# Splitting even attention's weights at other places: VectorE's second half inside the chunk that uses it, its first half behind the fourth unit

## The chip, the cores and the metric

The kernel runs on one core of a Trainium2 chip. The metric is the device time of one execution in microseconds (us). Three executions of the kernel before gave 1086.23, 1086.35 and 1087.93 us, so the median is 1086.35 us.

## The reference

Two model blocks run one after the other on 256 tokens of width 1024, in float32. The second block puts 16 learned tokens ahead of them (272 rows) and has two layers; the first of these has the "even" mixer, the only place that the change touches:

```python
proj = h @ w_in
qa, ka, va, qb, kb, vb, fb = jnp.split(proj, offs, axis=-1)
# differential attention: 4 heads, two maps each
s_a = einsum('bhmqd,bhmkd->bhmqk', qa_i, ka) * scale_a - slopes * dist
p_a = softmax(where(chunk_vis, s_a, -inf))
o_a = einsum('bhqk,bhkd->bhqd', p_a[:, :, 0] - lam * p_a[:, :, 1], va)
# forgetting attention: 8 heads
s_b = einsum('bhqd,bhkd->bhqk', qb_i, kb) * scale_b + cq_i - cum_f
o_b = einsum('bhqk,bhkd->bhqd', softmax(where(frame_vis, s_b, -inf)), vb)
```

A normalization of `o_a`, an output projection and a feed-forward part follow. The change alters no value, only when parts of the weights are prepared.

## The kernel before, in words

**Products with split weights.** Each large product is computed from high and low parts. A weight chunk (2048 columns of 128 rows, 1 MB) is loaded into `raw`; ScalarE copies it, rounded, into `whi` (line 861), VectorE subtracts to get `wlo` (line 1407), both in two halves of 1024 columns. TensorE then does three matmuls per step (lines 2074 to 2076): high by high, high by low, low by high. `raw`, `whi` and `wlo` have two slots, used in turn. SP's load of a chunk (line 506) waits until the chunk two before it has been split wholly. ScalarE's copy waits for the load and for TensorE to have ended the chunk two before. TensorE waits for the first half split at the first step of a chunk and for the second half at its middle (`qkv_products`).

**The stretch of the change.** The projection of the even mixer has twelve chunks. The first four run alone. The other eight (chunks 0 to 7 here: two of values, four of queries and keys for the forgetting heads, two of values) run with attention units mixed in. A unit is one head's map over one tile of query rows; units 0 to 23 are differential, from 24 on forgetting. `WITH` (line 106) gives chunks 0 to 5 four units each, chunk 6 three (24 to 26) and chunk 7 four (27 to 30). The rest follow alone. TensorE has 16 steps in a chunk and issues a unit's part after a quarter (in chunk 6 a third) of them: the scores of the next unit, the transposes of probabilities four units back, the value product five units back. So the last unit's part lies at the chunk's very end.

**What a unit asks of the others.** VectorE takes the row maximum of the unit's scores (line 1815) and normalizes the unit before it (lines 1823 to 1829). ScalarE does the exponential (line 1220), evicts transposes four units back (line 1234) and the value product five units back (line 1244). Behind chunks 2 to 5 (`holds_qk`), in the chunk that follows, ScalarE also evicts the high part of queries or keys in the second unit (line 1183), and VectorE subtracts their low part behind the second and third units (lines 1777 and 1779); GpSimd copies query rows to the other half of the partitions.

**The order of the work** is written out by hand: each engine has its own loop over chunks and units (ScalarE lines 1256 to 1265, VectorE 1859 to 1870, TensorE 2544 and on), and works through it in order. The places of the copies and splits for the next chunk are constants (lines 113 and 114): a number k means "behind the chunk's unit k", counted from 0. `HI_AT` and `LO_AT` hold behind value chunks, `QK_HI_AT` and `QK_LO_AT` behind query and key chunks; a place past the chunk's last unit is moved to that unit.

In chunks 3 to 6, ScalarE's queue is: unit 0; unit 1 with the two high evictions; first copy; unit 2; second copy; unit 3. VectorE's is: units 0 and 1, first low part, unit 2, second low part, first half split, unit 3, second half split. In chunk 6, which has no unit 3, both splits stand behind unit 2.

Of the kernel before, what the change touches and what calls it, by code (L numbers as in the profile page):

```python
# [66 lines left out]
C0, P0, E0, PER = {}, {}, {}, {}  # L67
# [38 lines left out]
WITH = [range(4 * c, 4 * c + 4) for c in range(6)] + [range(24, 27), range(27, 31)]  # L106
# [4 lines left out]
TURN_AT, TILES_BEHIND = 1, 1  # L111

HI_AT, LO_AT = (0, 1), (1, 2)
QK_LOW_AT, QK_HI_AT, QK_LO_AT = (1, 2), (1, 2), (2, 3)


def holds_qk(c):

    return 2 <= c < 6
# [28 lines left out]
def wait(eng, sem, value):  # L148

    if not isinstance(value, int) or value > 0:  # L150
        eng.wait_ge(sem, value)
# [49 lines left out]
def build(nc, a, out):  # L201
    with ExitStack() as ctx:
# [645 lines left out]
        def _(act):  # L848
# [14 lines left out]
            def split_at(c, halves=(0, 1)):  # L863
                if c < CHUNKS:
                    split_hi(c % 2, c // 2, CHUNK_END[c - 2] if c >= 2 else 0, halves)
# [215 lines left out]
            for k in range(KD):  # L1081
# [5 lines left out]
                if k in (3, 5):  # L1087
                    c = C0["gate_up"] + 2
# [71 lines left out]
            for j in range(4):  # L1160
                p = P0["ple_gate"] + j
                act.wait_ge(mm_done, E0["ple_gate"] + j + 1)
                for m in range(2):
                    k = 2 * j + m
# [5 lines left out]
                for m in range(2):  # L1170
                    k = 2 * j + m
# [4 lines left out]
            def qk_high(c, turn, chunk, tiles=(0, 1)):  # L1176

                act.wait_ge(mm_done, CHUNK_END[chunk])
                for m in tiles:
                    s0 = 8 * turn + 2 * (2 * (c % 2) + m)  # L1180
                    for half in range(2):
                        r = slice(64 * half, 64 * half + 64)
                        ins = A((qs if c % 4 < 2 else ks)[r, s0 + half, :], ps[2 * (c % 2) + m][r, 0:N2], ACT.Copy)
                    ins.then_inc(qk_hi, 1)
# [71 lines left out]
            for c in range(8):  # L1256
                for k, i in enumerate(WITH[c]):
                    if k == 1 and holds_qk(c - 1):
                        even_unit(i, lambda: qk_high(c + 1, 1, C0["even_v0"] + c - 1, (0,)))
                        qk_high(c + 1, 1, C0["even_v0"] + c - 1, (1,))  # L1260
                    else:
                        even_unit(i)
                    for half in range(2):
                        if c >= 1 and k == (QK_HI_AT if holds_qk(c - 1) else HI_AT)[half]:
                            split_at(C0["even_v0"] + c + 1, (half,))
            for i in range(ALONE, len(UNITS) + V_LAG):
                even_unit(i)
# [113 lines left out]
            for j in range(14):  # L1381
                split_at(C0["ffn_down1"] + j + 2)
                if 2 <= j < 6:
                    act.wait_ge(h_turned, 1)
                    t, half = j // 2 - 1, j % 2
# [8 lines left out]
        def _(dve):  # L1394
# [8 lines left out]
            def split_lo(c, slot, halves=(0, 1)):  # L1403

                for s in halves:
                    dve.wait_ge(w_hi_ready, 2 * c + s + 1)
                    V.tensor_tensor(w_half(wlo, c, s), raw_half(raw, c, s), f32(w_half(whi, c, s)), ALU.subtract).then_inc(w_lo_ready, 1)  # L1407

            def split_at(c, halves=(0, 1)):
                if c == C0["gate_up"]:  # L1410
                    split_aside(c, fw_hi, fw_lo, halves)
                elif c < CHUNKS:
                    split_lo(c, c % 2, halves)

            def split_aside(c, hi, lo, halves):

                for s in halves:
                    dve.wait_ge(w_hi_ready, 2 * c + s + 1)
                    V.tensor_tensor(lo[:, s * 1024:s * 1024 + 1024], raw[:, c % 2, s * 1024:s * 1024 + 1024],
                                    f32(hi[:, s * 1024:s * 1024 + 1024]), ALU.subtract).then_inc(w_lo_ready, 1)  # L1420
# [346 lines left out]
            def qk_low(c, turn, tiles=(0, 1)):  # L1767

                for m in tiles:
                    n = 2 * (c % 2) + m  # L1770
                    s0 = 8 * turn + 2 * n
                    bank = ps[2 * (c % 2) + m]
                    dve.wait_ge(qk_hi, 8 * turn + 2 * (c % 4) + m + 1)
                    for half in range(2):
                        r, other = (slice(64 * k, 64 * k + 64) for k in (half, 1 - half))
                        if c % 4 < 2:
                            ins = V.tensor_tensor(ql(s0 + half)[r], bank[r, 0:N2], f32(qs[r, s0 + half, :]), ALU.subtract)
                        else:
                            ins = V.tensor_tensor(ks[other, s0 + half, :], bank[r, 0:N2], f32(ks[r, s0 + half, :]), ALU.subtract)
                    ins.then_inc(qk_ready, 1)  # L1780
# [24 lines left out]
            def even_unit(i):  # L1805
                forget_gates(i)
                diff_norm(i - NORM)
                if i < len(UNITS):
                    t, diff, hd, m = UNITS[i]
                    n, w = TOK[t][1], SEEN[t]  # L1810
                    dve.wait_ge(u_s_done, i + 1)
                    wait(dve, u_exp, i - 1)
                    mask = alibi[0:n, hd, t, 0:w] if diff else mask2[0:n, t, 0:w]

                    V.tensor_tensor_reduce(s2[0:n, i % 2, 0:w], ps[score_bank(i)][0:n, 0:w], mask, -SC2, 3.0e38,
                                           ALU.add, ALU.min, small[0:n, i, 1:2]).then_inc(u_max, 1)
                if 1 <= i <= len(UNITS):
                    u = i - 1
                    t, diff, hd, m = UNITS[u]
                    n, w = TOK[t][1], SEEN[t]  # L1820
                    pu, inv = p2[u % P2][0:n, 0:w], small[0:n, u, 3:4]
                    dve.wait_ge(u_exp, u + 1)
                    link(V.reciprocal(inv, small[0:n, u, 2:3]))
                    if diff and m == 1:
                        link(V.tensor_tensor(inv, inv, neg_lam[0:n, :], ALU.mult))
                        dve.wait_ge(u_alone, ORDER[u] + 1)
                        V.scalar_tensor_tensor(pu, pu, inv, p2[(u - 1) % P2][0:n, 0:w], ALU.mult, ALU.add).then_inc(u_pn, 1)
                    else:
                        V.tensor_scalar(pu, pu, inv, None, ALU.mult).then_inc(u_alone if diff else u_pn, 1)
# [11 lines left out]
            def evacuate(c, tiles=(0, 1)):  # L1841

                if holds_qk(c):
                    qk_low(c + 2, 1, tiles)
                else:
                    v = VALUE_CHUNKS.index(c)
                    dve.wait_ge(mm_done, CHUNK_END[C0["even_v0"] + c])
                    wait(dve, even_v_turned, v)
                    for m in range(2):
                        V.tensor_copy(tb[:, m, :], ps[2 * (c % 2) + m][:, 0:N2]).then_inc(even_v_out, 1)  # L1850

            def even_value_tiles(c):

                v = VALUE_CHUNKS.index(c)
                dve.wait_ge(even_v_turned, v + 1)
                for t, (q0, n) in enumerate(TOK):
                    V.tensor_copy(ve[0:n, t, 256 * v:256 * v + 256], ps[2 * (c % 2) + t // 2][0:n, 256 * (t % 2):256 * (t % 2) + 256]).then_inc(ve_ready, 1)

            for c in range(8):
                for k, i in enumerate(WITH[c]):  # L1860
                    if k == 0 and c - 1 in VALUE_CHUNKS:
                        evacuate(c - 1)
                    if k == TURN_AT + TILES_BEHIND and c - 1 in VALUE_CHUNKS:
                        even_value_tiles(c - 1)
                    even_unit(i)
                    if k in QK_LOW_AT and holds_qk(c - 1):
                        evacuate(c - 1, (QK_LOW_AT.index(k),))
                    for half in range(2):
                        if c >= 1 and k == min((QK_LO_AT if holds_qk(c - 1) else LO_AT)[half], len(WITH[c]) - 1):
                            split_at(C0["even_v0"] + c + 1, (half,))  # L1870
            evacuate(7)
            for i in range(ALONE, len(UNITS) + V_LAG):
# [89 lines left out]
            def ret_decay(hd):  # L1962
                for st in range(3):
                    _, sn, t0 = KEYS[st]
                    u = 3 * hd + st
                    dve.wait_ge(rs_done, u + 1)
                    if st == 0 and hd >= 2:
                        dve.wait_ge(ro_done, 4 * (hd - 1))
                    V.tensor_tensor(rs[0:sn, hd % 2, st, t0:N2], ps[4 + u % 2][0:sn, t0:N2], decay[0:sn, hd, st, t0:N2], ALU.mult).then_inc(rs_ready, 1)
# [796 lines left out]
```

## Time and profile before

| | |
|---|---|
| median of three executions | 1086.35 us |
| the profiled execution, its own time | 1086.85 us |
| its span, first to last instruction | 1085.0 us |
| TensorE busy | 1069.5 us (99%) |
| VectorE busy | 779.5 us (72%) |
| ScalarE busy | 612.1 us (56%) |
| GpSimd busy | 340.3 us (31%) |
| chunks 3 to 7 of the even mixer begin at | 399.91, 408.25, 416.58, 424.58, 433.05 us |

All times within an execution count from the span's start. In the rows, PE is TensorE, DVE is VectorE, ACT is ScalarE, POOL is GpSimd and SPq is the queue from which SyncE issues transfers. A row of the timeline gives the start, the duration, the engine, the line of the kernel, the operation with its output and inputs, and a count where equal neighbours are merged; in brackets stands the idle time of the engine just before, with what ended it. Matmuls overlap, so the distance between starts tells more than their durations.

### The profile page before, as it was taken

The page shows a single profiled execution, that of the slowest core. Times are in us where ns is not written, and L with a number is a line of the kernel's source. Part 1 is how long each engine was busy: PE and PEld are TensorE (multiplying, and loading weights), DVE is VectorE, ACT ScalarE, POOL GpSimd, SP SyncE. Part 2 cuts the span into 40 slices and gives each one's busy share as a digit, 9 for nine tenths or more (in the row PEclk, how much of TensorE's full clock was granted, in tenths as well). Part 3 has the DMA queues.
Part 4 walks back from the last instruction along what each step waited for, and adds up shares of the span by engine and source line. Part 5 has one row for each costly group of instructions (what it writes and reads, how often), then busy time and mean ns, then how long its engine had stood idle before and what let it go on. Part 6 is the DMA issues. An engine that isn't in the chain of part 4 may idle for free.

```text
span 1085.0 us, 21658 instructions
## 1 busy us (share of the span) xinstructions
PE 1069.5 (99%) x8609; PEld 1032.4 (95%) x8609; DVE 779.5 (72%) x1398; ACT 612.1 (56%) x1143; POOL 340.3 (31%) x382
## 2 busy tenths in 40 slices
PE   9999999999999999999999999999999999999997
PEld 8977999999999999999999999999999999999886
DVE  5877589887669788868887554795566567887355
ACT  5657566556546657765656443674336546665432
POOL 3102423334412402246666111200034345665000
PEclk9999999999999999999999999999999999999999
DMA  8463448775565623235545555655405656555552
GB/s 238 128 204 120 118 128 220 207 204 166 182 217 162 215 90 118 79 102 175 191 157 186 174 181 183 228 165 189 156 1 194 195 176 229 180 193 180 194 191 95
DMA packets 196311, 182.10 MB, mean 168 GB/s; under 512 B 7120, under 2 KB 185715, under 8 KB 196083
## 3 DMA queue, kind: packets, MB, share of 16 engines
q1 hardware_dynamic: 195235, 175.74, 51.9%
q0 software_dynamic: 976, 4.99, 1.3%
q8 instruction: 68, 1.11, 0.4%
q14 instruction: 32, 0.26, 0.1%
HBM read 177.33 MB, written 1.05 MB: 164 GB/s over the span
## 4 chain that ended last, share of the span: by engine, by line
PE 89%; DVE 4%; ACT 3%; issue 2%; DMA 1%; POOL 0%; SPq 0%; DVEq 0%; ACTq 0%; POOLq 0%
PE ps L2074 24%; PE ps L2075 24%; PE ps L2076 24%; PE ps L2686 3%; PE ps L2685 3%; PE ps L2684 3%; DVE wlo L1407 2%; PE ps L2651 1%; PE ps L2251 1%; PE ps L2519 1%; DMA raw<-w_ffn_down 1%; ACT whi L861 1%; PE ps L2629 1%; PE ps L2600 0%; PE ps L2286 0%
## 5 line engine op out<-in xcount | busy, mean ns | idle before, releaser
L1407 DVE TENSOR_TENSOR wlo<-raw,whi 128x1024 fp32r<-128x1024 f32 x316 | 394.8, 1286 | 160.7 <-ACT whi L861 159.7
L861 ACT ACTIVATE whi<-raw 128x1024 fp32r<-128x1024 f32 x315 | 317.4, 1051 | 185.6 <-PE ps L2076 124.1
L2074 PE MATMUL ps<-xh,whi 128*128 128x256 f32 (+1 forms) x880 | 247.7, 281 | 1.1 <-DVE xl L1454 0.7
L2076 PE MATMUL ps<-xh,wlo 128*128 128x256 f32 (+1 forms) x880 | 245.1, 279 | 0.0
L2075 PE MATMUL ps<-xl,whi 128*128 128x256 f32 (+1 forms) x880 | 245.1, 278 | 0.0
L2074 PE MATMUL ps<-xrh,whi 128*128 128x274 f32 (+2 forms) x832 | 240.4, 289 | 0.9 <-DVE wlo L1407 0.8
L2076 PE MATMUL ps<-xrh,wlo 128*128 128x274 f32 (+2 forms) x832 | 237.6, 286 | 0.0
L2075 PE MATMUL ps<-xrl,whi 128*128 128x274 f32 (+2 forms) x832 | 237.6, 286 | 0.0
L2074 PEld LDWEIGHTS ps<-xh,whi 128*128 128x128 f32 x880 | 165.4, 188 | 2.5 <-DVE xl L1454 0.9
L2075 PEld LDWEIGHTS ps<-xl,whi 128*128 128x128 f32 x880 | 165.4, 188 | 0.1
L2076 PEld LDWEIGHTS ps<-xh,wlo 128*128 128x128 f32 x880 | 165.3, 188 | 0.0
L2074 PEld LDWEIGHTS ps<-xrh,whi 128*128 128x128 f32 x832 | 158.0, 190 | 2.0 <-issue 1.9
L2075 PEld LDWEIGHTS ps<-xrl,whi 128*128 128x128 f32 x832 | 158.0, 190 | 0.1
L2076 PEld LDWEIGHTS ps<-xrh,wlo 128*128 128x128 f32 x832 | 157.9, 190 | 0.0
L803 POOL TENSOR_TENSOR fa<-ra 128x272 f32<-128x272 f32 (+1 forms) x64 | 70.1, 1114 | 70.0 <-ACT ra L1303 70.0
L2076 PE MATMUL ps<-f0h,wlo 128*128 128x272 f32 x256 | 73.3, 287 | 0.0
L2074 PE MATMUL ps<-f0h,whi 128*128 128x272 f32 x256 | 73.3, 287 | 0.0
L2075 PE MATMUL ps<-f0l,whi 128*128 128x272 f32 x256 | 73.3, 286 | 0.0
L668 POOL TENSOR_TENSOR acc<-acc,sq 128x256 f32<-128x256 f32 (+1 forms) x46 | 53.8, 1170 | 36.5 <-ACT sq L903 25.7
L1896 DVE SCALAR_TENSOR_TENSOR ta<-mu,ps 128x272 f32<-128x272 f32 (+1 forms) x80 | 35.7, 487 | 24.1 <-PE ps L2076 24.1
L2684 PE MATMUL ps<-whi,fh 128*128 128x512 f32 (+1 forms) x136 | 51.3, 377 | 0.0
L2686 PE MATMUL ps<-wlo,fh 128*128 128x512 f32 (+1 forms) x136 | 51.2, 377 | 0.0
(390 smaller groups left out, 2083.3 us busy)
## 6 DMA issues: line engine op xcount, KB each, us to landing
raw<-ffn_w SPq DMA_DIRECT2D x128, 512.0 KB, 4.5
raw<-ret_w_in SPq DMA_DIRECT2D x48, 512.0 KB, 4.5
raw<-even_w_in SPq DMA_DIRECT2D x24, 512.0 KB, 4.7
raw<-w_ffn_gate SPq DMA_DIRECT2D x22, 512.0 KB, 4.1
raw<-w_ffn_up SPq DMA_DIRECT2D x22, 512.0 KB, 5.4
raw<-w_ffn_down SPq DMA_DIRECT2D x16, 512.0 KB, 4.5
raw<-ret_w_out SPq DMA_DIRECT2D x16, 512.0 KB, 4.5
raw<-w_in SPq DMA_DIRECT2D x11, 512.0 KB, 5.3
```

The lines of the kernel that those rows point to most:

```text
L668: nc.gpsimd.tensor_tensor(acc2[:, cols], acc2[:, cols], sq[:, k % 2, cols], ALU.add).then_inc(acc_ready, 1)
L803: nc.gpsimd.tensor_tensor(fa[:, u, cols], ra[:, u, cols], ra[:, u, cols], ALU.mult).then_inc(f_mul, 1)
L861: A(w_half(whi, 2 * use + slot, s), raw_half(raw, 2 * use + slot, s), ACT.Copy).then_inc(w_hi_ready, 1)
L1407: V.tensor_tensor(w_half(wlo, c, s), raw_half(raw, c, s), f32(w_half(whi, c, s)), ALU.subtract).then_inc(w_lo_ready, 1)
L1896: V.scalar_tensor_tensor(ta[:, m, cols], mu[:, cols], ps[bank + m][:, w:w + 1], ps[bank + m][:, 0:w], ALU.mult, ALU.add).then_inc(raw_sub, 1)
L2074: T.matmul(dst, w[0], x[0], start=first, stop=False)
L2075: T.matmul(dst, w[0], x[1], start=False, stop=False)
L2076: return T.matmul(dst, w[1], x[0], start=False, stop=last)
L2251: ins = T.matmul(ps[7 - m % 2][32 * g:32 * g + 32, 0:N1], diag[m][:, TS * g + i, :], taps_in[:, m, g, TG * i:TG * i + N1], start=i == 0, s ...
L2684: T.matmul(dst, f1h[:, kt, at_t], w[0], start=first, stop=False)
L2685: T.matmul(dst, f1l[:, kt, at_t], w[0], start=False, stop=False)
L2686: ins = T.matmul(dst, f1h[:, kt, at_t], w[1], start=False, stop=kt == FT2 - 1)
```

## The change

The constant for ScalarE's copies behind query and key chunks goes from the second and third units to the third and fourth (in chunk 6 both fall on its third and last unit). VectorE's first half split goes behind the fourth unit (in chunk 6 behind the third), and its second half split into the next chunk, behind that chunk's first unit. Chunks 4 to 7 are prepared in this way; the others keep their places.

```diff
--- before.py
+++ after.py
@@ -111,7 +111,7 @@
 TURN_AT, TILES_BEHIND = 1, 1
 
 HI_AT, LO_AT = (0, 1), (1, 2)
-QK_LOW_AT, QK_HI_AT, QK_LO_AT = (1, 2), (1, 2), (2, 3)
+QK_LOW_AT, QK_HI_AT, QK_LO_AT = (1, 2), (2, 3), 3
 
 
 def holds_qk(c):
@@ -1261,7 +1261,7 @@
                     else:
                         even_unit(i)
                     for half in range(2):
-                        if c >= 1 and k == (QK_HI_AT if holds_qk(c - 1) else HI_AT)[half]:
+                        if c >= 1 and k == min((QK_HI_AT if holds_qk(c - 1) else HI_AT)[half], len(WITH[c]) - 1):
                             split_at(C0["even_v0"] + c + 1, (half,))
             for i in range(ALONE, len(UNITS) + V_LAG):
                 even_unit(i)
@@ -1865,8 +1865,12 @@
                     even_unit(i)
                     if k in QK_LOW_AT and holds_qk(c - 1):
                         evacuate(c - 1, (QK_LOW_AT.index(k),))
+                    if k == 0 and holds_qk(c - 2):
+                        split_at(C0["even_v0"] + c, (1,))
+                    if k == min(QK_LO_AT, len(WITH[c]) - 1) and holds_qk(c - 1):
+                        split_at(C0["even_v0"] + c + 1, (0,))
                     for half in range(2):
-                        if c >= 1 and k == min((QK_LO_AT if holds_qk(c - 1) else LO_AT)[half], len(WITH[c]) - 1):
+                        if c >= 1 and k == LO_AT[half] and not holds_qk(c - 1):
                             split_at(C0["even_v0"] + c + 1, (half,))
             evacuate(7)
             for i in range(ALONE, len(UNITS) + V_LAG):
```

## Rows read from the trace of the kernel before

**Rows 1.** The page: TensorE's busy time and share; granted clock in 40 slices.
```profile
PE 1069.5 (99%) x8609; PEld 1032.4 (95%) x8609; DVE 779.5 (72%) x1398; ACT 612.1 (56%) x1143; POOL 340.3 (31%) x382
...
PEclk9999999999999999999999999999999999999999
```

**Rows 2.** The page: the chain of waits that ended last, by engine.
```profile
PE 89%; DVE 4%; ACT 3%; issue 2%; DMA 1%; POOL 0%; SPq 0%; DVEq 0%; ACTq 0%; POOLq 0%
```

**Rows 3.** TensorE's waits from 400 to 470 us: total, times, longest.
```profile
PE ps L2074 <- DVE wlo L1407: 0.8, 2, 0.7
```

**Rows 4.** Timeline of TensorE: first matmuls of chunks 4 to 7; chunk 5's second half.
```profile
408.25 0.36 PE L2074 MATMUL ps<-xrh,whi 128*128 128x272 f32 x1
...
416.58 0.36 PE L2074 MATMUL ps<-xrh,whi 128*128 128x272 f32 x1 [0.18 <-DVE wlo L1407]
...
420.42 0.37 PE L2074 MATMUL ps<-xrh,whi 128*128 128x272 f32 x1
...
424.58 0.36 PE L2074 MATMUL ps<-xrh,whi 128*128 128x272 f32 x1
...
433.05 0.36 PE L2074 MATMUL ps<-xrh,whi 128*128 128x272 f32 x1 [0.66 <-DVE wlo L1407]
```

**Rows 5.** Timeline of VectorE: splits for chunks 5 and 7; a unit between.
```profile
415.21 1.23 DVE L1407 TENSOR_TENSOR wlo<-raw,whi 128x1024 fp32r<-128x1024 f32 x1
...
416.46 0.24 DVE L1815 CUSTOM_DVE_ANT_0 ta<-ps,alibi 80x80 f32<-80x80 f32 x1
...
417.16 1.21 DVE L1407 TENSOR_TENSOR wlo<-raw,whi 128x1024 fp32r<-128x1024 f32 x1
...
431.68 1.23 DVE L1407 TENSOR_TENSOR wlo<-raw,whi 128x1024 fp32r<-128x1024 f32 x1
```

**Rows 6.** Timeline of ScalarE: evictions of value products, and weight copies.
```profile
402.52 0.22 ACT L1244 ACTIVATE e_mem<-ps 128x64 f32<-128x64 f32 x1 [1.59 <-PE ps L2519]
...
405.58 1.06 ACT L861 ACTIVATE whi<-raw 128x1024 fp32r<-128x1024 f32 x1
...
430.55 1.06 ACT L861 ACTIVATE whi<-raw 128x1024 fp32r<-128x1024 f32 x1
...
432.43 0.24 ACT L1244 ACTIVATE e_mem<-ps 128x80 f32<-128x80 f32 x1 [0.31 <-PE ps L2519]
...
432.56 1.05 ACT L861 ACTIVATE whi<-raw 128x1024 fp32r<-128x1024 f32 x1
```

**Rows 7.** Timeline of TensorE: value products (L2519), and matmuls that follow one.
```profile
402.29 0.37 PE L2074 MATMUL ps<-xrh,whi 128*128 128x272 f32 x1
...
405.99 0.62 PE L2519 MATMUL ps<-e_mem,ve 128*128 128x128 f32 x4
406.37 0.37 PE L2074 MATMUL ps<-xrh,whi 128*128 128x272 f32 x1
...
413.86 0.69 PE L2519 MATMUL ps<-e_mem,ve 128*128 128x128 f32 x4
414.31 0.37 PE L2074 MATMUL ps<-xrh,whi 128*128 128x272 f32 x1
...
422.09 0.43 PE L2519 MATMUL ps<-sq,ve 128*128 128x80 f32 x2
422.31 0.38 PE L2074 MATMUL ps<-xrh,whi 128*128 128x272 f32 x1
...
432.05 0.34 PE L2519 MATMUL ps<-e_mem,ve 128*128 128x80 f32 x2
```

**Rows 8.** Transfers issued from 395 to 440 us: KB each, median us to landing.
```profile
raw<-even_w_in SPq DMA_DIRECT2D x6, 512.0 KB, 4.3
```

**Rows 9.** Timeline of GpSimd: its copy of query rows.
```profile
412.39 0.41 POOL L756 CAST qs<-qs 64x272 fp32r<-64x272 f32 x1 [3.54 <-ACT qs L1183]
```

**Rows 10.** Busy time by stretch: engines in rows 1's order, clock, DMA share, GB/s.
```profile
455.00:467.00 12.00, 11.07 (x102) 10.19 (x100) 7.83 (x39) 10.45 (x49) 5.29 (x8) 1.00 0.01 3
...
1080.00:1085.00 5.00, 0.00 (x0) 0.00 (x0) 2.59 (x4) 0.25 (x2) 0.00 (x0) 0.60 0.30 115
```

## The prediction, made before the changed kernel was seen

> **What bounds the kernel now.** The table of engines comes first: TensorE is busy for 1069.5 of 1085.0 us, and its granted clock is full in every slice [rows 1]. The chain of waits says the same: 89% of it is TensorE and 4% VectorE [rows 2]. So a change can win at most the few microseconds in which TensorE waits, and a stall added to its queue is paid in full. Next, TensorE's waits between 400 and 470 us, the stretch of the change: the longest entry is VectorE's weight split (line 1407), 0.8 us in two waits [rows 3]. The timeline shows where they are: at the first matmul of chunks 5 and 7. The four chunks in question start at 408.25, 416.58, 424.58 and 433.05 [rows 4]; call these S4 to S7. The next view is VectorE's queue [rows 5]. The first half of chunk 5's low weights begins at 415.21 and takes 1.23, so it ends at 416.44, and chunk 5 starts 0.14 later. For chunk 7 it is 431.68 plus 1.23, so 432.91, and again TensorE starts 0.14 later. **TensorE already starts these chunks on the end of the first half split**, and the change puts that half later. ScalarE's queue [rows 6] shows what comes ahead of the split: the high-weight copy of 1.06 us, at 405.58 for chunk 4 and at 430.55 for chunk 7.
>
> **The change part by part.** It adds and removes no arithmetic: the same eight copies and eight splits run, four halves of each kind per engine at another place in its queue. Chunks 4 to 7 are the ones split behind query and key chunks 3 to 6.
>
> *1. ScalarE's first copy, from behind the second unit to behind the third.* This looks harmless, since ScalarE has room. But ScalarE works through its list in order, and the third unit ends with an eviction of a value product that TensorE issues at its own third unit, about three quarters through the chunk. TensorE issued these products at 405.99 (chunk 3), 413.86 (chunk 4) and 422.09 (chunk 5), and went on with the next weights' matmul at 406.37, 414.31 and 422.31 [rows 7]. How soon does an eviction follow? At 402.29 TensorE went on after such a product, and ScalarE's eviction, which had idled 1.59 us on it, began at 402.52 [rows 6, 7]: 0.23 later. The copy then starts 0.13 after the eviction (432.43 to 432.56) and the split 1.13 after the copy's start (430.55 to 431.68) [rows 5, 6]. The split takes 1.23, TensorE follows after 0.14. Hence the earliest start of the next chunk is 0.23 + 0.13 + 1.13 + 1.23 + 0.14 = 2.86 us after TensorE has gone on from its third unit.
>
> For chunk 4: 406.37 + 2.86 = 409.23, against 408.25: **+0.98**. For chunk 5 I carry the delay along: third unit of chunk 4 at 414.31 − 408.25 = 6.06 after its start, so 409.23 + 6.06 + 2.86 = 418.15, against 416.58: 1.57 in all, **+0.59** more. For chunk 6: 422.31 − 416.58 = 5.73, so 418.15 + 5.73 + 2.86 = 426.74, against 424.58: 2.16 in all, **+0.59** more.
>
> *2. Chunk 6 has three units only.* Both copies for chunk 7 now come behind its third and last unit, whose value product is the last thing TensorE does in the chunk. The eviction began at 432.43, 7.85 after S6 [rows 6]; in the changed kernel at 426.74 + 7.85 = 434.59. From there 0.13 + 1.13 + 1.23 + 0.14 = 2.63, so chunk 7 starts at 437.22 against 433.05: 4.17 in all, **+2.01** more. This is the largest term. Today this copy stands ahead of the eviction, at 430.55, two microseconds earlier.
>
> *3. VectorE's first half, behind the fourth unit.* By itself this costs one unit's maximum and normalization: 416.46 to 417.16, 0.70 us [rows 5]. It lies in parallel with part 1: for chunk 5, the second low half of the query chunk ends where the first half began, at 415.21 plus the 0.7 or so inherited from chunk 4's late start; with the fourth unit's 0.70 that gives 416.6, while ScalarE's copy (414.31 + 0.98 + 0.23 + 0.13 + 1.06) ends at 416.71. The two nearly coincide, so I add nothing for VectorE. If only VectorE counted, it would be 0.70 for each of three chunks and nothing for chunk 7, where the place is the same: 2.1 us. That is the lower end for parts 1 and 2.
>
> *4. The second half, into the chunk that uses it.* VectorE takes it behind the chunk's first unit; TensorE wants it at the chunk's middle, 420.42 − 416.58 = 3.84 after its start [rows 4]. The second copy follows the fourth unit, whose work on ScalarE hangs on transposes that TensorE does 0.6 before the chunk's end; an exponential, an eviction and the 1.06 copy bring it to about 0.5 after the new start, and the split ends some 1.3 later. About 2 us are left, so I cost it at nothing. If the cover were gone, each chunk would pay the excess; nothing in the trace shows more than 1 us of it.
>
> *5. Queues behind.* The load of chunk c+2 waits for the second half of chunk c, so SP's loads leave a few microseconds later (one unit and a split, with the stall). A load lands in 4.3 us [rows 8] and its first copy comes more than a chunk later, over 8 us, so this is hidden; without the slack, the excess over it would be added to a chunk's start. GpSimd's copies of query rows wait for ScalarE's query evictions (3.54 us of idling before one [rows 9]) and for VectorE's low query parts; the order of those does not change, so they only move along. No DMA is added.
>
> *6. What comes free.* In chunk 7 VectorE evicts the value chunk and does unit 27 before the second half, not after; it goes into the attention tail better ahead. TensorE idles 0.93 us in 455 to 467 [rows 10], which bounds this from above; below it is nothing. The tail swings between TensorE and ScalarE rather than VectorE, so I take 0.1.
>
> **The clock** [rows 10]. In the tail the granted clock stays at 1.00 (2.4 GHz) through 0.93 us of idling in 12; in the last 5 us, when TensorE's work is over, the mean is 0.60. The new gap ahead of chunk 7 is about 2.6 us (the last product, issued 432.05 − 424.58 = 7.47 after S6 [rows 7], at 434.2 and some 0.3 long, to 437.22), longer than any gap before it inside the work. The rows leave open whether this lowers the clock; my sum takes no change. The Trainium skill (TensorE: Matmul & The Clock Gate, Part 1: The HAM clock gate) says that an idle array falls back to half of its clock and must be busy again to get it back. By that rule, if it applied to this gap, the stretch behind it would be slower and the sum larger; it is the third rival.
>
> **Sum.** 0.98 + 0.59 + 0.59 + 2.01 − 0.1 = 4.1 us. The profiled execution took 1086.85 with a span of 1085.0, so it would become 1090.95; the median of the runs shown is 0.5 lower, so the forecast is **1090.4**.
>
> **The rivals.**
> *First, only VectorE's place counts.* If the eviction doesn't hold ScalarE, the cost is part 3's 2.1 us: 1088.4. For it: today the split of chunks 4 to 6 is late through VectorE. Against it: ScalarE's list is in order, and it waited 1.59 us at such an eviction. Chance 0.10.
> *Second, the second half comes late too*, and TensorE stops in the middle of chunks 4 to 7: at about 0.5 us each 2 more, 1092.4. It decides if ScalarE's second copy ends over 2.5 us after a chunk's start. Chance 0.09.
> *Third, the clock falls* in the gap before chunk 7. TensorE's work there takes about 11 us at 2.4 GHz; at 1.2 GHz half of it would cost 5 more: 1095. Every row with short idling shows 1.00; chance 0.04.
> *Fourth, on the other side: not slower.* VectorE, relieved of 1.23 us before each chunk's first unit, runs ahead by more than the 0.70 of the fourth unit, the first half is ready in time and the waits for weights vanish: 0.84 us of them [rows 4], and up to 0.93 of the tail: 1084.6 to 1085.5. It decides at ScalarE's copy: for chunk 5 this would have to end by 415.2. The eviction ahead of it can't begin before 414.5 even without the stall inherited, and the copy takes 1.06. Against it too, the relieved split still stands ahead of the chunk's second unit, on which the query evictions hang. Chance 0.06.
> *That the change does nothing* (order kept, waits the same) would be 1086.4; the new conditions do change both queues in four chunks, so 0.02.
>
> **How the numbers follow.** The forecast has 0.69. A measurement of this kernel can tell about 0.2%, 2.2 us, from no change, so the first rival lies at the edge and is split. Faster by more: 0.02, since even the fourth rival hardly reaches it. Within: 0.02 of no change, 0.04 of the fourth and 0.06 of the first, 0.12. Slower: 0.86. The range must hold the forecast with its bounds (tail gain up to 0.93; 0.2 to 0.3 either way for each of the four chained starts) and reaches down towards the first rival's 1088.4 and up towards the second's 1092.4: 1088.5 to 1092.0.
>
> **What would show it.** TensorE's waits for the weight split in this stretch grow from 0.8 to about 5 us; chunks 4 to 7 start about 1.0, 1.6, 2.2 and 4.2 later; ahead of each, in order: eviction, first copy, first split, matmul, without gaps. ScalarE's first copy for chunk 7 follows an eviction at about 434.6. No wait appears in the middle of a chunk, the clock stays at 1.00, the tail is shifted as a whole. A first split that starts well after its copy's end would show the first rival; a matmul of the second half that waits, the second.

## The result, and the profile after

Six executions of the changed kernel took 1090.4 to 1092.24 us, median **1091.7**; six of the kernel before 1086.23 to 1088.05, median 1087.14. The ratio is 1.0042 (95% interval 1.0032 to 1.0052): **slower by 0.42%**, some 4.6 us. The profiled execution took 1091.42 us with a span of 1089.6.

The page of the changed kernel, busy times and the chain of waits by engine, answering to [rows 1, 2]:

```profile
PE 1070.7 (98%) x8609; PEld 1034.2 (95%) x8609; DVE 780.4 (72%) x1398; ACT 611.9 (56%) x1143; POOL 340.7 (31%) x382
...
PE 94%; DVE 3%; ACT 2%; issue 1%; DVEq 0%; POOL 0%; ACTq 0%; POOLq 0%
```

TensorE's work is nearly the same, 1070.7 us against 1069.5, and the span is 4.6 longer: TensorE waits more. Its waits from 400 to 475 us, answering to [rows 3] (line 2078 is line 2074 of before, moved by the four added lines):

```profile
PE ps L2078 <- DVE wlo L1407: 4.9, 4, 2.6
```

4.9 us in four waits, against 0.8 in two. The timeline of TensorE has them at the first matmuls of chunks 4 to 7, answering to [rows 4]; the fourth row is chunk 6's last value product:

```profile
409.77 0.36 PE L2078 MATMUL ps<-xrh,whi 128*128 128x272 f32 x1 [0.82 <-DVE wlo L1407]
...
418.75 0.36 PE L2078 MATMUL ps<-xrh,whi 128*128 128x272 f32 x1 [0.83 <-DVE wlo L1407]
...
427.31 0.36 PE L2078 MATMUL ps<-xrh,whi 128*128 128x272 f32 x1 [0.65 <-DVE wlo L1407]
...
434.87 0.34 PE L2523 MATMUL ps<-e_mem,ve 128*128 128x80 f32 x2
...
437.84 0.36 PE L2078 MATMUL ps<-xrh,whi 128*128 128x272 f32 x1 [2.62 <-DVE wlo L1407]
```

In the execution of before chunk 3 began at 399.91, here at 400.40; the half microsecond between comes from elsewhere (last section). Counted from chunk 3's start, chunks 4 to 7 begin 1.03, 1.68, 2.24 and 4.30 us later than before, and the first product of the output projection, behind the attention tail, 4.10 later. VectorE's queue, answering to [rows 5]: three first halves, and at 419.32 the second half of chunk 5:

```profile
408.40 1.23 DVE L1407 TENSOR_TENSOR wlo<-raw,whi 128x1024 fp32r<-128x1024 f32 x1 [0.21 <-ACT whi L861]
...
417.38 1.22 DVE L1407 TENSOR_TENSOR wlo<-raw,whi 128x1024 fp32r<-128x1024 f32 x1 [0.43 <-ACT whi L861]
...
419.32 1.22 DVE L1407 TENSOR_TENSOR wlo<-raw,whi 128x1024 fp32r<-128x1024 f32 x1
...
436.47 1.23 DVE L1407 TENSOR_TENSOR wlo<-raw,whi 128x1024 fp32r<-128x1024 f32 x1 [2.04 <-ACT whi L861]
```

Three of the four first halves now wait for a copy of ScalarE, that of chunk 7 for 2.04 us. In two later profiles of the same kernel the fourth, for chunk 6, waits for its copy too, 0.16 and 0.17 us. Each of the four is followed by TensorE 0.14 to 0.15 us after its end (417.38 + 1.22 = 418.60, chunk 5 at 418.75). What the copies wait for is in ScalarE's queue, answering to [rows 6]:

```profile
416.12 0.28 ACT L1244 ACTIVATE e_mem<-ps 128x128 f32<-128x128 f32 x1 [0.57 <-PE ps L2523]
...
416.30 1.05 ACT L861 ACTIVATE whi<-raw 128x1024 fp32r<-128x1024 f32 x1
...
435.25 0.24 ACT L1244 ACTIVATE e_mem<-ps 128x80 f32<-128x80 f32 x1 [1.26 <-PE ps L2523]
...
435.39 1.05 ACT L861 ACTIVATE whi<-raw 128x1024 fp32r<-128x1024 f32 x1
```

ScalarE idles 0.57 and 1.26 us for a value product of TensorE, evicts it, and only then copies.

### The profile page after: what moved, and what is told of

It reads as the page before. It is cut to its first block, busy times and chain, and to the rows that moved or that the text cites. A ratio compares the mean times of both kernels' runs of the same rounds, so it can differ in the third digit from the quotient of the medians.

```text
span 1089.6 us, 21658 instructions
## 1 busy us (share of the span) xinstructions
PE 1070.7 (98%) x8609; PEld 1034.2 (95%) x8609; DVE 780.4 (72%) x1398; ACT 611.9 (56%) x1143; POOL 340.7 (31%) x382
## 4 chain that ended last, share of the span: by engine, by line
PE 94%; DVE 3%; ACT 2%; issue 1%; DVEq 0%; POOL 0%; ACTq 0%; POOLq 0%
PE ps L2078 26%; PE ps L2080 25%; PE ps L2079 25%; PE ps L2690 3%; PE ps L2689 3%; PE ps L2688 2%; PE ps L2655 1%; PE ps L2255 1%; PE ps L2523 1%; DVE wlo L1407 1%; PE ps L2633 1%; ACT whi L861 1%; PE ps L2604 0%; PE ps L2290 0%; PE ps L2164 0%
## 5 line engine op out<-in xcount | busy, mean ns | idle before, releaser
L2689 PE MATMUL ps<-whi,fl 128*128 128x512 f32 (+1 forms) x136 | 51.2, 377 | 0.0
```

The source lines that it names most:

```text
L2689: T.matmul(dst, f1l[:, kt, at_t], w[0], start=False, stop=False)
```

## The experiments

Theory A is the prediction's: the first copy stands behind the third unit's eviction in ScalarE's list, so the next chunk can't start before the chain eviction, copy, split, matmul has run. Rival B puts the whole loss on VectorE's new places, rival C on the second half. All figures of this table are from the timelines of single profiled executions: starts of chunks 4 to 7 and of the first output product, counted from the same execution's chunk 3 start, minus the same for before (8.34, 16.67, 24.67, 33.14 and 66.51 us).

| kernel | chunk 4 | 5 | 6 | 7 | output |
|---|---|---|---|---|---|
| changed | +1.03 | +1.68 | +2.24 | +4.30 | +4.10 |
| ScalarE's copies back | +0.96 | +1.12 | +1.45 | +1.45 | +1.33 |
| ScalarE's copies alone | +1.03 | +2.62 | +4.11 | +6.07 | +7.34 |
| second half alone | +0.01 | +0.12 | +0.13 | +0.12 | 0.00 |
| copy ahead of the eviction | +0.95 | +1.09 | +1.42 | +1.89 | +1.73 |
| chunk 6's copies back | +1.03 | +1.68 | +2.27 | +2.26 | +2.10 |
| VectorE's first half back | +1.03 | +1.71 | +2.44 | +4.41 | +5.77 |
| first half earlier | −0.04 | −0.46 | −0.74 | −1.59 | −1.76 |

**ScalarE's copies back.**

```diff
-QK_LOW_AT, QK_HI_AT, QK_LO_AT = (1, 2), (2, 3), 3
+QK_LOW_AT, QK_HI_AT, QK_LO_AT = (1, 2), (1, 2), 3
```

> The changed kernel with ScalarE's two copies back behind the second and third units; VectorE's splits stay at their new places. Theory A (the first copy, queued behind the third unit's eviction, sets the start of the next chunk): the eviction no longer holds the copy, VectorE's fourth unit is what is left; against the kernel before, chunk 4 starts about 0.8 us later, chunk 5 about 1.0, chunk 6 1.3 to 1.8, chunk 7 1.5 to 1.8 (counted from chunk 3's start), so the time is 1.3 to 1.8 us above the kernel before, and the 2 us step from chunk 6 to chunk 7 is gone. Rival B (VectorE's new places alone set it): as the changed kernel, chunk 7 4.3 us later.

Measured: 1088.28 us, ratio 1.0014 (1.0005 to 1.0024). TensorE's timeline at chunks 4 and 7:

```profile
409.07 0.36 PE L2078 MATMUL ps<-xrh,whi 128*128 128x272 f32 x1 [0.75 <-DVE wlo L1407]
...
434.36 0.37 PE L2078 MATMUL ps<-xrh,whi 128*128 128x272 f32 x1 [0.66 <-DVE wlo L1407]
```

With the copies back, 1.45 of the 4.30 us at chunk 7 are left: that is what VectorE's places cost by themselves, and the late copies put 2.85 on top. B, which gives the whole loss to VectorE, falls. The time rose by 1.0 us between the medians and by 1.5 by the ratio, where 1.3 to 1.8 was expected. Chunk 7's wait is the 0.66 of before. Chunk 4 is later than the 0.8 expected, because its split took 1.44 us in place of 1.23:

```profile
407.49 1.44 DVE L1407 TENSOR_TENSOR wlo<-raw,whi 128x1024 fp32r<-128x1024 f32 x1
```

GpSimd was still copying the query rows beside it, in its timeline:

```profile
407.32 0.53 POOL L763 CAST ql_forget<-ql_forget 64x272 fp32r<-64x272 f32 x1
```

**The copy ahead of the eviction.** Everything else is as changed.

```diff
+                    elif k == 2 and holds_qk(c - 1):
+                        even_unit(i, lambda: split_at(C0["even_v0"] + c + 1, (0,)))
                     else:
                         even_unit(i)
                     for half in range(2):
+                        if half == 0 and holds_qk(c - 1):
+                            continue
```

> The changed kernel with ScalarE's first copy put between the third unit's exponential and its eviction, and nothing else. Theory A: chunk 7, where the copy waited longest for the eviction, gains about 1.5 us, chunks 4 to 6 gain 0.2 to 0.4 each until VectorE's fourth unit binds; chunk 7 then starts about 2.0 us later than before in place of 4.3, and the time is about 1.8 us above the kernel before. Rival B: the copy's place does not matter, chunk 7 stays 4.3 us later.

Measured: 1088.82 us, ratio 1.0013 (1.0004 to 1.0023). ScalarE's copy and the eviction in chunk 3, then TensorE at chunks 4 and 7:

```profile
407.37 1.05 ACT L861 ACTIVATE whi<-raw 128x1024 fp32r<-128x1024 f32 x1
...
408.44 0.28 ACT L1244 ACTIVATE e_mem<-ps 128x128 f32<-128x128 f32 x1
```

```profile
410.52 0.36 PE L2082 MATMUL ps<-xrh,whi 128*128 128x272 f32 x1 [0.74 <-DVE wlo L1411]
...
436.26 0.36 PE L2082 MATMUL ps<-xrh,whi 128*128 128x272 f32 x1 [1.13 <-DVE wlo L1411]
```

The copy is in the same unit, but ahead of the eviction, and no longer waits: chunk 7 goes from +4.30 to +1.89, the output from +4.10 to +1.73. This is the sharpest test of A, since only the order of two neighbours on one engine differs. The 1.73 us left at the output are near the 1.33 of VectorE's places.

**Chunk 6's copies back.**

```diff
-if c >= 1 and k == min((QK_HI_AT if holds_qk(c - 1) else HI_AT)[half], len(WITH[c]) - 1):
+if c >= 1 and k == ((1, 2) if c == 6 else QK_HI_AT if holds_qk(c - 1) else HI_AT)[half]:
```

> The changed kernel with ScalarE's two copies of chunk 6 alone back behind its second and third unit; chunks 3 to 5 as changed. Theory A: chunks 4 to 6 start as in the changed kernel (1.0, 1.7, 2.2 us later than before, from chunk 3's start), chunk 7 only about 2.3 later, the time is about 2.1 us above the kernel before: the step of 2 us belongs to the three-unit chunk. Otherwise (the delay is caught up or handed on elsewhere): chunk 7 later than 3 us.

Measured: 1089.25 us, ratio 1.0020 (1.0010 to 1.0030). TensorE at chunks 6 and 7:

```profile
428.12 0.36 PE L2078 MATMUL ps<-xrh,whi 128*128 128x272 f32 x1 [0.65 <-DVE wlo L1407]
...
436.58 0.37 PE L2078 MATMUL ps<-xrh,whi 128*128 128x272 f32 x1 [0.65 <-DVE wlo L1407]
```

Chunk 7 comes at +2.26: the three-unit chunk alone was worth 2.04 us, as the prediction's second part had it.

**The second half alone.** The kernel before, with only this moved (the change's new limit in ScalarE's line stays in; at these places it alters nothing):

```diff
-QK_LOW_AT, QK_HI_AT, QK_LO_AT = (1, 2), (1, 2), (2, 3)
+QK_LOW_AT, QK_HI_AT, QK_LO_AT = (1, 2), (1, 2), 2
...
+                    if k == 0 and holds_qk(c - 2):
+                        split_at(C0["even_v0"] + c, (1,))
+                    if k == min(QK_LO_AT, len(WITH[c]) - 1) and holds_qk(c - 1):
+                        split_at(C0["even_v0"] + c + 1, (0,))
                     for half in range(2):
-                        if c >= 1 and k == min((QK_LO_AT if holds_qk(c - 1) else LO_AT)[half], len(WITH[c]) - 1):
+                        if c >= 1 and k == LO_AT[half] and not holds_qk(c - 1):
```

> The kernel before with VectorE's second half split alone moved into the chunk that uses it; first half and ScalarE's copies at the old places. Theory A: it is hidden; chunks 4 to 7 start within 0.3 us of before (from chunk 3's start), no wait in the middle of a chunk, the time within 0.5 us. Rival C (the second half in the chunk costs by itself, through a wait at the middle or through the units behind it): over 1 us slower, with a wait of TensorE at a chunk's middle.

Measured: 1086.66 us, ratio 0.9995 (0.9986 to 1.0005). TensorE's waits for splits, and VectorE's first and second half for chunk 4:

```profile
PE ps L2078 <- DVE wlo L1407: 0.9, 2, 0.7
```

```profile
407.54 1.23 DVE L1407 TENSOR_TENSOR wlo<-raw,whi 128x1024 fp32r<-128x1024 f32 x1
...
410.55 1.22 DVE L1407 TENSOR_TENSOR wlo<-raw,whi 128x1024 fp32r<-128x1024 f32 x1
```

Chunk 4 began at 408.91, and the second half was ready at 410.55 + 1.22 = 411.77, a microsecond ahead of the chunk's middle. C falls: by itself this part of the change costs nothing at the output.

**ScalarE's copies alone.** The kernel before, with only the copies late:

```diff
-QK_LOW_AT, QK_HI_AT, QK_LO_AT = (1, 2), (1, 2), (2, 3)
+QK_LOW_AT, QK_HI_AT, QK_LO_AT = (1, 2), (2, 3), (2, 3)
...
-if c >= 1 and k == (QK_HI_AT if holds_qk(c - 1) else HI_AT)[half]:
+if c >= 1 and k == min((QK_HI_AT if holds_qk(c - 1) else HI_AT)[half], len(WITH[c]) - 1):
```

> The kernel before with ScalarE's two copies alone moved behind the third and fourth units; VectorE's splits stay at the old places. Theory A: the chain eviction, copy, split, matmul is the same as in the changed kernel, so chunks 4 to 7 start about 1.0, 1.6, 2.2 and 4.2 us later than before (from chunk 3's start), and the time is 4 to 5 us above the kernel before. Rival B: VectorE's places are the old ones, so no change (within 0.5 us).

Measured: 1093.83 us, ratio 1.0060 (1.0045 to 1.0075). B falls again, but A missed the size: the time rose by about 6.5 us where 4 to 5 was expected; chunk 4 is as expected, the rest worse. VectorE (first half, second half, next unit) and ScalarE (exponential, second copy):

```profile
407.91 1.23 DVE L1407 TENSOR_TENSOR wlo<-raw,whi 128x1024 fp32r<-128x1024 f32 x1 [1.06 <-ACT whi L861]
...
411.40 1.23 DVE L1407 TENSOR_TENSOR wlo<-raw,whi 128x1024 fp32r<-128x1024 f32 x1 [1.41 <-ACT whi L861]
...
412.54 0.23 DVE L1815 CUSTOM_DVE_ANT_0 ta<-ps,alibi 80x80 f32<-80x80 f32 x1
```

```profile
409.58 0.47 ACT L1220 ACTIVATE ra<-ta,small 128x208 f32<-128x208 f32 x1 [1.71 <-DVE small L1815]
...
410.31 1.05 ACT L861 ACTIVATE whi<-raw 128x1024 fp32r<-128x1024 f32 x1
```

The two engines take turns waiting. VectorE's fourth unit stands behind the first half, ScalarE's exponential waits 1.71 us for that unit, its second copy follows, VectorE's second half waits 1.41 for it, and the next chunk's first unit stands behind the second half. With the copies this late, moving the second half into the next chunk takes that link out.

**VectorE's first half back.** The changed kernel with one constant:

```diff
-QK_LOW_AT, QK_HI_AT, QK_LO_AT = (1, 2), (2, 3), 3
+QK_LOW_AT, QK_HI_AT, QK_LO_AT = (1, 2), (2, 3), 2
```

> The changed kernel with VectorE's first half split back behind the third unit; ScalarE's copies late and the second half in the chunk that uses it, as in the changed kernel. Theory A (with the copy behind the eviction, VectorE's own place no longer matters): the split waits for the copy, chunk 7 starts 4.2 to 5 us later than before (from chunk 3's start), the time is 4 to 5 us above the kernel before; and since the late copies alone, with the second half at its old place, gave 7.3 us, the move of the second half wins back 2.5 to 3.3 of it. Rival B (VectorE's place behind the fourth unit is half of the cost): chunk 7 only 2 to 3 us later, about 1.5 us faster than the changed kernel.

Measured: 1092.72 us, ratio 1.0055 (1.0040 to 1.0071), some 6 us above the kernel before where 4 to 5 was expected. Chunk 7 is at +4.41 against +4.30: with the copies behind the eviction, the first half's place on VectorE matters no more, and B falls. Against the copies alone the second half's move wins 6.07 − 4.41 = 1.66 us at chunk 7, less than the 2.5 to 3.3 expected. From chunk 7 to the output 1.36 us more are lost, where the changed kernel gains 0.20; there the granted clock fell. Stretches of 1 us behind the wait, columns as in [rows 10], in this kernel and then in the changed one's first profile:

```profile
436.00:437.00 1.00, 0.00 (x0) 0.00 (x0) 0.81 (x1) 1.00 (x2) 0.00 (x0) 1.00 0.00 0
437.00:438.00 1.00, 0.44 (x3) 0.47 (x4) 0.97 (x3) 0.10 (x1) 0.00 (x0) 0.94 0.00 0
438.00:439.00 1.00, 1.00 (x6) 1.00 (x5) 0.96 (x6) 0.39 (x1) 0.00 (x0) 0.50 0.00 0
439.00:440.00 1.00, 1.00 (x6) 1.00 (x6) 1.00 (x2) 0.23 (x2) 0.00 (x0) 0.50 0.00 0
440.00:441.00 1.00, 1.00 (x7) 1.00 (x7) 0.20 (x2) 0.00 (x0) 0.00 (x0) 0.50 0.00 0
441.00:442.00 1.00, 1.00 (x9) 1.00 (x9) 0.78 (x4) 0.89 (x2) 0.00 (x0) 0.85 0.47 106
```

```profile
436.00:437.00 1.00, 0.00 (x0) 0.00 (x0) 0.53 (x1) 1.00 (x2) 0.00 (x0) 1.00 0.00 0
...
438.00:439.00 1.00, 1.00 (x9) 1.00 (x9) 0.96 (x6) 0.10 (x1) 0.00 (x0) 1.00 0.00 0
```

In the first the granted clock is 0.50 (1.2 GHz) from 438 to 441 us, behind the wait, in the second it stays at 1.00 (2.4 GHz). In the run with the copies alone it was 0.50 behind the wait too, and 1.27 us more were lost up to the output. Would the changed kernel fall as well?

> The changed kernel once more, for the clock behind the 2.62 us wait ahead of chunk 7: two other kernels with this same wait showed a granted clock of 0.50 for about 3 us behind it, the changed kernel's own profile showed 1.00. Theory A2 (the wait lowers the clock in some executions and not in others): times of the changed kernel spread over two groups about 1.4 us apart beyond the spread of the kernel before; a profile shows either 1.00 or 0.50 behind the wait, and where it shows 0.50 chunk 7 takes about 1.4 us more. Rival (the other two kernels lowered it through something of their own): clock 1.00 again.

> As the run before, a further profile of the same kernel: 1.00 or 0.50 behind the 2.62 us wait; theory A2 gives 0.50 in at least one of the two, the rival in neither.

Measured: five executions of 1090.52 to 1093.0 us, median 1091.26, ratio 1.0045 (1.0031 to 1.0059), and one of 1091.85. Both profiles kept 1.00 behind the wait, as the rival has it. The times decide nothing: the five lie 2.5 us apart, and fifteen of the kernel before, run beside them, 3.15. So five profiles have a wait of 2.62 us there, and two of them lost the clock; the changed kernel was not seen to. What tells the two kernels from the changed one stays open.

**The first half earlier.** If lateness of the first half is the cost, moving it the other way should win. ScalarE's first copy goes between the first unit's exponential and its eviction, its second behind the second unit. VectorE's first split goes behind the second unit, into its idle time ahead of the low query part, its second behind the third. In the constants, -1 stands for a place that is written out in the loop instead.

```diff
-QK_LOW_AT, QK_HI_AT, QK_LO_AT = (1, 2), (1, 2), (2, 3)
+QK_LOW_AT, QK_HI_AT, QK_LO_AT = (1, 2), (-1, 1), (-1, 2)
...
+                    elif k == 0 and holds_qk(c - 1):
+                        even_unit(i, lambda: split_at(C0["even_v0"] + c + 1, (0,)))
...
                     even_unit(i)
+                    if k == 1 and holds_qk(c - 1):
+                        split_at(C0["even_v0"] + c + 1, (0,))
```

> The kernel before with the first half moved the other way in chunks 3 to 6: ScalarE's first copy between the first unit's exponential and eviction, its second copy behind the second unit; VectorE's first split behind the second unit and ahead of the low part of queries, where it idles, its second split behind the third unit. Theory A (the first half sets the chunk starts): TensorE's waits for weights between 400 and 440 us vanish, chunks 4 to 7 start 0.05, 0.4, 0.7 and 1.4 us earlier than before (from chunk 3's start), and the time falls by about 1.4 us (0.13%). Rival D (units, not weights, would set the starts next: the low query parts that come 0.1 to 1.2 us later): TensorE waits for query or key parts instead, gain under 0.5 us or a loss.

> The kernel with the first half earlier once more: no wait for weights between 400 and 440 us, the stretch from chunk 3's start to the first output product 1.76 us shorter than before, and with more rounds a median 1.0 to 1.8 us under the kernel before with an interval below 1. Rival (the gain is lost in later stages): a median within 0.5 us of it.

Measured: 1085.99 us, ratio 0.9992 (0.9983 to 1.0001), and again 1085.26, ratio **0.9990** (0.9981 to 0.9998). TensorE at chunks 4, 5 and 7, the last behind chunk 6's value product; ScalarE's copy and eviction; VectorE's split and low part of queries:

```profile
408.38 0.37 PE L2078 MATMUL ps<-xrh,whi 128*128 128x272 f32 x1
...
416.29 0.37 PE L2078 MATMUL ps<-xrh,whi 128*128 128x272 f32 x1
...
431.49 0.34 PE L2523 MATMUL ps<-e_mem,ve 128*128 128x80 f32 x2
431.63 0.37 PE L2078 MATMUL ps<-xrh,whi 128*128 128x272 f32 x1
```

```profile
401.00 1.05 ACT L861 ACTIVATE whi<-raw 128x1024 fp32r<-128x1024 f32 x1
...
402.69 0.22 ACT L1244 ACTIVATE e_mem<-ps 128x64 f32<-128x64 f32 x1 [0.64 <-PE ps L2523]
```

```profile
402.80 1.22 DVE L1409 TENSOR_TENSOR wlo<-raw,whi 128x1024 fp32r<-128x1024 f32 x1
...
404.07 0.89 DVE L1779 TENSOR_TENSOR ql_forget<-ps,qs 64x272 fp32r<-64x272 f32 x2
```

VectorE's queue in the kernel before, with the idle time that the split now fills, and the first halves for chunks 4 and 6:

```profile
403.91 0.89 DVE L1777 TENSOR_TENSOR ql_forget<-ps,qs 64x272 fp32r<-64x272 f32 x2 [1.19 <-ACT qs L1183]
...
406.88 1.23 DVE L1407 TENSOR_TENSOR wlo<-raw,whi 128x1024 fp32r<-128x1024 f32 x1
...
423.21 1.23 DVE L1407 TENSOR_TENSOR wlo<-raw,whi 128x1024 fp32r<-128x1024 f32 x1
```

No wait of TensorE is left between 398 and 445 us. The split fills the 1.19 us in which VectorE had idled, the copy the time before the eviction. The output comes 1.76 us earlier (1.74 in the second profile), against 1.4 expected. The first interval still includes 1, the second lies just below it: the kernel beats the one before by little, the changed one by much more.

The gain is twice the 0.84 us of [rows 3]. In the kernel before all four chunks started 0.14 us after the end of their first half, chunk 4 (406.88 + 1.23 + 0.14 = 408.25) and chunk 6 (423.21 + 1.23 + 0.14 = 424.58) too, where the list has no wait. Before chunk 7 TensorE's last product had started at 432.05 and the chunk at 433.05, 1.00 us later; here it is 0.14, so 0.86 is won where the list has 0.66. The list counts idle time from the modelled end of a matmul, and matmuls overlap, so it comes out too small.

## Why the prediction was right

The forecast was 1090.4 us with a range of 1088.5 to 1092.0; the median is 1091.7.

*Part 1* (the first copy behind the eviction) gave starts at +0.98, +1.57 and +2.16; measured +1.03, +1.68 and +2.24. The chain of 2.86 us held to 0.1 at each link, and the order experiment shows the eviction as its head.

*Part 2* (three units in chunk 6) gave +4.17, measured +4.30; its own step, 2.01, was 2.06 in the changed kernel and 2.04 by taking it back.

*Part 3* said that VectorE's fourth unit and ScalarE's copy nearly coincide, and that VectorE alone would cost 2.1 us. It costs 1.45 at chunk 7 and 1.33 at the output. The sizes behind it were off: 0.96 and not 0.70 for chunk 4, whose split was slowed beside GpSimd, and only 0.16 and 0.33 for the next two; why so little is not shown. Nothing more for chunk 7 is right (1.45 at chunk 6 and at chunk 7). With ScalarE's copies late, VectorE's place adds nothing, as the sum had it.

*Part 4* (the second half at nothing) is right: moved by itself it costs 0.12 us at chunk 7 and 0.00 at the output.

*Part 6* (the tail): 4.30 − 4.10 = 0.20 where 0.1 stood. Its reason, that the second half comes later in chunk 7, is not shown: the kernel with the first half earlier leaves that half in its place and gains 0.17 in the same stretch. In all 4.10 us in the profiles, where the sum had 4.1; that it comes out so exactly is luck, as chunk 7 began 0.13 later than summed and the tail won 0.10 more.

*The first rival* (only VectorE's place) falls with the copies put back; *the second* (second half late too) falls, as no matmul of a second half waited; *the fourth* (not slower) falls. Its 0.84 us for the waits was too small as well: the chunk starts held 1.59 at chunk 7, as the first half moved earlier shows. *The third*, the clock behind the wait, was given a chance of 0.04 and a price of 5 us. The clock did fall in two other kernels with the same wait. There chunk 7 to the output took 1.3 to 1.4 us longer than in the kernel before and 1.5 to 1.6 longer than in the changed one, not 5: the rows at 0.50 are about three, not half of the work there. The Trainium skill's rule (TensorE: Matmul & The Clock Gate, Part 1: The HAM clock gate), that an idle array falls to half of its clock, agrees with those two profiles; three of the changed kernel kept 1.00. That the clock was full in every slice before is more than [rows 1] can show, since a 9 there stands for 0.9 and more.

That the median lies 1.3 us above the forecast is not the change's doing as far as the profiles show. The forecast stood on a median of 1086.35; six executions of before have 1087.14, which is 0.8 of it. The rest is within what executions differ by. Of the 4.6 us between the two profiled spans, 0.49 lie ahead of chunk 3 (last section) and 4.10 from there to the output; behind it both take 618.6.

## What to carry to other kernels

When work is moved back in an engine's list, look at what the last instruction ahead of its new place waits for: a copy that is itself ready takes over the wait of an eviction in front of it. Price the chain from there to the bounding engine, and look at the shortest turn of the loop first, where "behind the third unit" means the very end. If the bounding engine already starts on the end of a step, moving that step later costs time, and the gain lies in idle time ahead of it. Whether it starts so is read from the ends and starts in the timeline, not from the list of waits alone.

## What the runs showed of the hardware that was not expected

*The clock falls without a long wait.* In the changed kernel's first profile it fell around 105 us, far from the change. Columns as in [rows 10], first the changed kernel, then the one before:

```profile
102.00:104.00 2.00, 1.16 (x8) 0.68 (x7) 1.83 (x8) 1.33 (x8) 0.66 (x1) 1.00 1.05 365
...
106.00:107.00 1.00, 1.00 (x7) 1.00 (x7) 0.00 (x0) 0.60 (x1) 0.00 (x0) 0.50 0.00 0
...
109.00:110.00 1.00, 1.00 (x11) 1.00 (x10) 0.64 (x1) 0.15 (x1) 1.00 (x2) 1.00 0.00 0
```

```profile
102.00:104.00 2.00, 1.16 (x9) 0.69 (x6) 1.93 (x8) 1.34 (x8) 0.55 (x1) 1.00 1.07 369
...
106.00:107.00 1.00, 0.79 (x7) 0.59 (x6) 0.28 (x1) 0.99 (x4) 0.00 (x0) 1.00 0.00 0
```

TensorE had waited 0.82 us at most in one piece there and was busy for 1.16 of the 2 us before 104. In the kernel before it was the same two numbers, and the clock stayed at 1.00, so they don't tell the two apart. The same fall is in the profiles of the second half alone, the copy ahead, chunk 6's copies back and the changed kernel's third, and not in the other seven, the one of before among them. With it chunk 3 starts between 400.40 and 401.23, without it between 399.42 and 400.08. None of the five is one of the two that lost the clock behind the wait ahead of chunk 7. Which executions it meets the runs don't show.

*A split and a copy of GpSimd hold each other up.* The 1024-column split takes 1.23 us alone. It took 1.44 in the two kernels where it began 0.17 and 0.15 us after the start of GpSimd's last query copy (the copies back and the copy ahead of the eviction). In the changed kernel it began when that copy had 0.06 us left, and took 1.23. The other way round it is GpSimd that loses: in the kernel before a copy that began 0.10 us after the start of a split took 1.40 us in place of 0.41, and the split its 1.23.

```profile
406.98 1.40 POOL L761 CAST ql_forget<-ql_forget 64x272 fp32r<-64x272 f32 x1
```

The Trainium skill (GPSIMD Engine Reference, 1. Specifications) says that GpSimd shares its memory interfaces with VectorE, with contention where a VectorE instruction has two such inputs, as this one has; these rows agree.
